# Second SwiGLU: gate and up columns of a group in one PSUM bank, and an earlier load of the mixer's output weights

### What is the reference?

```python
def _swiglu(h, w_in, w_out):
    gate, up = jnp.split(h @ w_in, 2, axis=-1)      # w_in is 1024 x 5632
    return (jax.nn.silu(gate) * up) @ w_out         # w_out is 2816 x 1024

def reference(x, ...):                              # x is 1 x 1024 x 1024, float32
    for l in range(DEPTH):                          # DEPTH = 1
        x = x + 0.5 * _swiglu(_rmsnorm(x, norm_ffn1[l]), w_ffn1_in[l], w_ffn1_out[l])
        x = x + _hybrid_mixer(_rmsnorm(x, norm_mix[l]), w_mix_in[l], ..., w_mix_out[l])
        x = x + 0.5 * _swiglu(_rmsnorm(x, norm_ffn2[l]), w_ffn2_in[l], w_ffn2_out[l])
    return _rmsnorm(x, norm_final)
```

### Which lines change?

The weights of w_ffn2_in are laid out in DRAM so that a tile holds, for half of the 1,024 input features, the 256 gate and the 256 up columns of a group side by side. A group's first tile ("front") and second tile ("back") accumulate into one bank of 512 columns: 12 matmuls each, of 128x512, where there were 24 of 128x256 for gate and 24 for up. The sigmoid and the hidden product wait for the back tile. The bytes loaded and split stay the same. The mixer's output weights wait for `key_ready` 4 instead of 6.

```diff
...
                 if kind == "down":
                     load(base + n, w_out[g])
                 else:
-                    load(base + n, w_in[g + (GROUPS if kind == "up" else 0)])
+                    load(base + n, w_in[2 * g + (kind == "back")])
 
             def load_x_nat(c):
                 sp.dma_start(x_nat[:, c, :], x_in[c * P:(c + 1) * P, :]).then_inc(x_nat_loaded[c // 2], 16)
...
                 at_col += width
             for n in range(EARLY2):
                 load_ffn(N_FFN2, n, w2_in, w2_out)
-            sp.wait_ge(key_ready, 6)
+            sp.wait_ge(key_ready, 4)
             for i, chunk in enumerate(OUT_CHUNKS):
                 sp.dma_start(out_w[i][:, :, :].rearrange("p c d -> p (c d)"), wm_out[chunk // 2])\
                     .then_inc(out_w_loaded[i], 16)
...
 
             for n in range(3 * GROUPS):
                 kind, c = pair_kind(n)
-                if kind == "gate":
+                if kind == "front" and c > 0:
+                    hidden2_hi(c - 1)
+                if kind == "back":
                     sigmoid2(c)
-                    if c > 0:
-                        hidden2_hi(c - 1)
                 if n + AHEAD2 < 3 * GROUPS:
                     split2_hi(n + AHEAD2)
             hidden2_hi(GROUPS - 1)
...
                 dve.wait_ge(sig2_ready, c + 1)
                 link(dve.scalar_tensor_tensor(out=now, in0=ps[:, 4 + s, 0:PAIR], scalar=r_tok[:, 0:1],
                                               in1=sig2[:, s, :], op0=ALU.mult, op1=ALU.mult))
-                dve.wait_ge(up2_ready, c + 1)
-                dve.scalar_tensor_tensor(out=now, in0=ps[:, 2 + s, 0:PAIR], scalar=r_tok[:, 0:1],
+                dve.scalar_tensor_tensor(out=now, in0=ps[:, 4 + s, PAIR:], scalar=r_tok[:, 0:1],
                                          in1=now, op0=ALU.mult, op1=ALU.mult).then_inc(hid2_ready, 1)
 
             def hidden2_lo(c):
...
 
             pe.wait_ge(pt_split, 2 * HEADS)
 
-            def columns2(n, c, bank, ready):
+            def columns2(c, back, ready):
+                n = front_pair(c) + back
                 pe.wait_ge(weights_split, N_FFN2 + n + 1)
                 w = w2_cols[n % RING2]
-                wait(pe, hid2_ready, c - 1)
-                for k in range(KD):
-                    if n == 0:
-                        pe.wait_ge(xg2_split, k + 1)
-                    ins = product(ps[:, bank, 0:PAIR], lambda b, _: xg2[:, b, k, :],
+                if back == 0:
+                    wait(pe, hid2_ready, c - 1)
+                for k in range(KH):
+                    if c == 0:
+                        pe.wait_ge(xg2_split, KH * back + k + 1)
+                    ins = product(ps[:, 4 + c % 2, :], lambda b, _: xg2[:, b, KH * back + k, :],
                                   lambda a, _: w[:, a, k, :], (k,),
-                                  first=k == 0, last=k == KD - 1)
+                                  first=back == 0 and k == 0, last=back == 1 and k == KH - 1)
                 ins.then_inc(ready, 1)
 
             def turn2(c):
...
                     ins.then_inc(down2_ready, 1)
 
             for c in range(GROUPS):
-                columns2(gate_pair(c), c, 4 + c % 2, gate2_ready)
+                columns2(c, 0, front2_ready)
                 if c > 0:
                     turn2(c - 1)
-                columns2(gate_pair(c) + 1, c, 2 + c % 2, up2_ready)
+                columns2(c, 1, back2_ready)
                 if c > 0:
                     down2(c - 1)
             down2(GROUPS - 1)
...
     taps = np.asarray(inputs["conv_w"])[0].reshape(TAPS, 2, P).transpose(2, 1, 0).reshape(P, -1)
     x = np.asarray(inputs["x"])[0]
     def column_tiles(w):
-        return w.reshape(KD, P, -1, PAIR).transpose(2, 1, 0, 3).reshape(-1, P, KD * PAIR)
+        return w.reshape(2, KH, P, 2, GROUPS, PAIR).transpose(4, 0, 2, 1, 3, 5).reshape(-1, P, KD * PAIR)
 
     def row_tiles(w):
         return w.reshape(-1, 2, P, D).transpose(0, 2, 1, 3).reshape(-1, P, 2 * D)
...
```

More of the change, by code:

```diff
@@ L102, with front_pair @@
 SBUF_START, SBUF_END = 16512, 229344
-def gate_pair(g):
+def front_pair(g):
     return 3 * g - 1 if g else 0
@@ L115, in pair_kind @@
     for g in range(GROUPS):
[L116 to L119, removed]
+        if n == front_pair(g):
+            return "front", g
+        if n == front_pair(g) + 1:
+            return "back", g
         if n == down_pair(g):
@@ L268, in trunk @@
         slots2 = (at_h0, at_h1, at_c, xt0, xt0 + 16 * KB)
-        w2_cols = [at(o, "w2_cols%d" % i, [P, 2, KD, PAIR], F32R) for i, o in enumerate(slots2)]
+        w2_cols = [at(o, "w2_cols%d" % i, [P, 2, KH, BANK], F32R) for i, o in enumerate(slots2)]
         w2_rows = [at(o, "w2_rows%d" % i, [P, 2, 2, D], F32R) for i, o in enumerate(slots2)]
@@ L399, in trunk @@
         part_ready = sem("part_ready")
-        gate2_ready, up2_ready, sig2_ready = sem("gate2_ready"), sem("up2_ready"), sem("sig2_ready")
+        front2_ready, back2_ready = sem("front2_ready"), sem("back2_ready")
+        sig2_ready = sem("sig2_ready")
         hid2_ready, hid2_turned = sem("hid2_ready"), sem("hid2_turned")
@@ L999, in split2_hi @@
                     before, g = pair_kind(n - RING2)
-                    act.wait_ge({"gate": gate2_ready, "up": up2_ready, "down": down2_ready}[before],
+                    act.wait_ge({"front": front2_ready, "back": back2_ready, "down": down2_ready}[before],
                                 g + 1)
@@ L1054, in sigmoid2 @@
                     act.wait_ge(hid2_ready, c - 1)
-                act.wait_ge(gate2_ready, c + 1)
+                act.wait_ge(back2_ready, c + 1)
                 act.activation(sig2[:, c % 2, :], ps[:, 4 + c % 2, 0:PAIR], ACT.Sigmoid,
@@ L1710, in _ @@
                 kind, c = pair_kind(n)
-                if kind == "gate" and c > 0:
+                if kind == "front" and c > 0:
                     hidden2_lo(c - 1)
-                if kind == "up":
+                if kind == "back":
                     hidden2(c)
```

### What does the profiler show before the change?

The page is one execution under the profiler, slowest core; times in us unless marked ns, Lnnn a source line. Parts: engine busy times, 40 slices in busy tenths (PEclk is TensorE's granted clock), DMA queues, the critical chain, the costliest instruction groups (busy, mean ns, idle before and its releaser), DMA issues.

```text
span 945.6 us, 12130 instructions; the slowest of 8 cores (939.7 to 945.6 us)
## 1 busy us (share of the span) xinstructions
PE 911.4 (96%) x4712; PEld 777.7 (82%) x4712; DVE 671.6 (71%) x999; ACT 451.2 (48%) x693; POOL 7.3 (1%) x22
## 2 busy tenths in 40 slices
PE   4789999999999999999999999999999999999997
PEld 3788888888888888888787888888889998769996
DVE  3669766766776767666457876777926876889895
ACT  4544443443443443444343444466724634687773
POOL 0000000000000000000000000000100000000000
PEclk8899999999999999999999999999999999999998
DMA  8102331482324213321799323233402430799990
GB/s 270 65 4 98 133 100 67 130 267 71 100 89 146 100 67 125 122 87 56 226 319 319 115 93 119 79 133 112 144 1 90 153 115 1 223 339 345 344 329 22
DMA packets 28584, 135.25 MB, mean 143 GB/s; under 512 B 2576, under 2 KB 2640, under 8 KB 17008
## 3 DMA queue, kind: packets, MB, share of 16 engines
q1 hardware_dynamic: 28032, 133.50, 42.0%
q0 software_dynamic: 352, 0.73, 0.2%
q10 hardware_dynamic: 144, 0.26, 0.1%
HBM read 113.77 MB, written 20.71 MB: 142 GB/s over the span
## 4 chain that ended last, share of the span: by engine, by line
PE 86%; DVE 6%; DMA 4%; ACT 2%; issue 1%; SPq 0%; ACTq 0%; DVEq 0%
PE ps L1744 82%; DMA x_nat<-in_x 1%; DMA raw<-hidden 1%; PE ps L1951 1%; DMA zone<-in_w_out 1%; DVE w_cols L1101 1%; DVE xc_B L1101 1%; DVE op L1101 1%; ACT bt L660 1%; ACT xc_B L660 1%; DVE pt L1101 1%; DVE blocks L1095 1%; PE ps L2015 0%; PE ps L1953 0%; DMA hidden<-blocks 0%
## 5 line engine op out<-in xcount | busy, mean ns | idle before, releaser
L1744 PE MATMUL ps<-xc_B,op 128*128 128x512 f32 (+1 forms) x1008 | 218.4, 373 | 16.6 <-DVE xc_B L1101 16.6
L1744 PE MATMUL ps<-xc_T,op 128*128 128x512 f32 x960 | 224.7, 389 | 2.1 <-ACT part L660 2.0
L1744 PEld LDWEIGHTS ps<-xc_B,op 128*128 128x128 f32 x1008 | 178.7, 192 | 49.1 <-DVE xc_B L1101 17.4
L1744 PEld LDWEIGHTS ps<-xc_T,op 128*128 128x128 f32 x960 | 180.0, 188 | 40.6 <-ACT part L660 3.3
L1744 PE MATMUL ps<-op,op 128*128 128x512 f32 x924 | 210.3, 389 | 0.3 <-DVE op L1101 0.3
L1744 PEld LDWEIGHTS ps<-op,op 128*128 128x128 f32 x924 | 173.2, 188 | 37.2 <-DVE op L1101 1.3
L1101 DVE TENSOR_TENSOR op<-raw,op 128x512 fp32r<-128x512 f32 x205 | 139.4, 686 | 48.3 <-ACT op L660 48.1
L660 ACT ACTIVATE op<-raw 128x512 fp32r<-128x512 f32 x205 | 127.2, 624 | 96.4 <-PE ps L1744 87.0
L660 ACT ACTIVATE part<-ps 128x512 f32<-128x512 f32 x80 | 47.8, 597 | 121.2 <-PE ps L1744 121.2
L660 ACT ACTIVATE op<-zone 128x512 fp32r<-128x512 f32 x77 | 48.6, 631 | 98.8 <-PE ps L1744 93.6
L1101 DVE TENSOR_TENSOR op<-zone,op 128x512 fp32r<-128x512 f32 x77 | 53.0, 689 | 51.1 <-ACT op L660 51.1
(11 more groups left out here) (198 smaller groups left out, 909.9 us busy)
## 6 DMA issues: line engine op xcount, KB each, us to landing
raw<-in_w_in SPq DMA_DIRECT2D x43, 1024.0 KB, 14.0
raw<-hidden SPq DMA_DIRECT2D x14, 1024.0 KB, 4.9
hidden<-blocks SPq DMA_DIRECT2D x11, 1280.0 KB, 6.6
raw<-in_w_out SPq DMA_DIRECT2D x11, 1024.0 KB, 20.8
zone<-in_w_out SPq DMA_DIRECT2D x8, 1024.0 KB, 16.2
raw<-in_wm_in SPq DMA_DIRECT2D x8, 1024.0 KB, 4.9
hidden<-blocks SPq DMA_DIRECT2D x11, 512.0 KB, 2.8
raw<-hidden SPq DMA_DIRECT2D x7, 768.0 KB, 4.1
```

Of the source, the lines that this page charges most:

```text
L1744: ins = pe.matmul(dst, w_of(a, k), x_of(b, k), start=first and k == ks[0] and (a, b) == PASSES[0], stop=last and k == ks[-1] and (a, b) == ...
```

### How fast was the old version?

| | |
|---|---|
| time, median of 3 runs | 947.0 us (946.44 to 947.4) |
| span of the profiled execution | 945.6 us (slowest core; the others 939.7 to 945.5) |
| PE busy over the span | 911.4 us, 96% |
| DVE, ACT busy | 671.6 us (71%), 451.2 us (48%) |
| chain that ended last | PE 86%, DVE 6%, DMA 4%, ACT 2% |
| gate and up matmuls of the second SwiGLU | 528 of 128x256, 67.4 us busy |
| its output-row matmuls | 132 of 128x512, 32.1 us busy |
| split of one weight tile | ACT 1,915 ns, then DVE 2,283 ns |
| four key products of the mixer, ends | 782.6, 790.3, 800.8, 808.1 us |
| 860 to 880 us: busy PE, DVE, ACT, DMA | 20.00, 17.61, 15.00 us, 1.00 |

### What was predicted before the run?

TensorE's matmuls were taken to bound the second SwiGLU. 2.8 to 3.4 us over 11 groups, plus about 0.45 us at the start, less 0.1 to 0.4 us at the end, made 3 to 3.5 us: 943.8 us, range 942.3 to 945.6 us.

### Did it help?

About level: a run takes 0.26% less time than it did.

The kernel takes 944.71 us (median of 11 runs) against 947.0 us before. Its ratio to the kernel before is 0.9974, with a 95% interval of 0.9964 to 0.9984: faster by 1.5 to 3.4 us. Ratios leave out the executions in which a die ran at a lowered clock, and medians hold them, so where the two differ the ratio counts. In the runs of the experiments the kernel before took 947.7 us beside them.

A forecast was written before the change was run, and what follows sets the result against it.

The forecast's parts named there:

- TensorE sets the pace of the stage, and its matmuls are where the time comes from: Second SwiGLU: the chain runs on TensorE's matmuls from 842.4 us to the end of the products, almost nothing between them.
- 0.26 to 0.3 us less in a group: Each of 11 groups: 24 wide matmuls for 48 narrow save 0.26 us, up to 0.3 us; 2.8 to 3.4 us over all.
- The start gains another 0.45 us: First 72 narrow matmuls: they waited about 0.45 us for the splitting of x, which wide matmuls mostly hide.
- the forecast's own spacing: TensorE in the second SwiGLU: 0.120 us for a narrow matmul, at most 0.229 us for a wide one.
- Nothing is lost at the first turn of the hidden block: Start of the second SwiGLU: the forecast counted only the gain of about 0.45 us there and no loss.
- The end loses 0.1 to 0.4 us: Last group: the sigmoid and two VectorE steps follow the back product, half an output product hides them; 0.1 to 0.4 us lost.
- 3 to 3.5 us had been summed: Whole second SwiGLU: the gain over 11 groups with the two edges, start and end, comes to 3 to 3.5 us.
- Alone, the wider matmuls might starve, and the early load prevents it: Weight loads: a group would need 374 GB/s against about 345; the early load gives back some 12 us of transfer.
- VectorE has room for the shorter period: VectorE in each group: 0.77 us idle, more than the 0.3 us that the period shrinks.
- the slower outcome near 950 us: Second SwiGLU: VectorE or the DMA delays splits, stretching each group by 0.5 us, ending near 950 us; slower given 0.05.

### Why was the prediction right, and which terms were off?

The stage below runs from the first transpose of x2 on TensorE to the start of the last 18 output matmuls; a group is one of its 11 rounds, and in each a pair of transposes on TensorE turns the hidden block of the group before.

The main cause: 528 matmuls of 256 columns became 264 of 512, and one wide matmul costs less than two narrow ones. Groups of 48 narrow and 12 wide took 8.49 us, groups of 36 wide take 8.20 us; 8.20 / 36 is 0.228 us for a wide one, which leaves (8.49 - 12 x 0.228) / 48 = 0.120 us for a narrow one, and 24 x (0.240 - 0.228) = 0.29 us a group. Stretches of one kind agree: 24 narrow ones alone took 2.89 us, 12 wide ones 2.75 us. With narrow matmuls in the changed kernel, gate and up in a bank each and all else of it kept, the group was back at 8.71 us with its transposes and the time at 947.77 us (ratio 1.0003); with the wide matmuls and the late load of the output weights the ratio was 0.9971, as good as the whole change's 0.9974.

- **TensorE sets the pace of the stage, and its matmuls are where the time comes from: right.** The chain lies on TensorE for all but the two edges, and the stage got 2.52 us shorter (93.87 to 91.35), which is the ratio of 0.9974 (2.5 of 947.0 us).
- **0.26 to 0.3 us less in a group: right.** It measured 0.29 us (8.71 to 8.42, with the transposes). The weight loads of TensorE point the same way: for the narrow matmuls they were busy 65.3 of the 67.4 us of the matmuls, for the wide ones 48.7 of 64.2. That a narrow matmul is bound by its weight load was not tested by itself. The Trainium skill (TensorE: Matmul & The Clock Gate, "Back-to-back issue gap") gives the spacing of single matmuls at full clock as N / 2.4 + 2.5 ns, 109.2 ns for 256 and 215.8 ns for 512 columns. By that formula, as an estimate, a group would gain only 24 x 2.5 = 60 ns. The trace has 120 and 228 ns and 290 ns a group, and the trace decides.
- **The start gains another 0.45 us, as wide matmuls, slower for each part of x, hide the splitting of x: mis-sized, and the reason was the layout.** The first 72 narrow matmuls took 9.19 us; the forecast's own spacing makes them 8.64, so its wait was 0.55 us, not 0.45. The first 36 wide ones took 8.44 us, 0.75 us less: 1.5 groups' worth of width is 1.5 x 0.29 = 0.43 us, and 0.32 us are left for the edge. With narrow matmuls in the new layout the first 72 took 8.86 us, also 0.33 us less than 9.19: there gate and up both use each part of x as it comes, and the width is not needed for it.
- **Nothing is lost at the first turn of the hidden block: wrong, a step that the forecast left out.** The first sigmoid, which now waits for the second tile, had come to stand behind a 1.9 us weight split on ScalarE. TensorE stood 0.21 us for it, and the pair of transposes took 0.44 instead of 0.22 us. With that sigmoid put ahead of the split both were gone, and the stage fell by another 0.54 us, to 90.81 us.
- **The end loses 0.1 to 0.4 us: the mechanism right, one term missing.** The last sigmoid starts only when the last back tile is done (928.82 us); with two VectorE steps of 0.49 us and the hand-overs the hidden block is ready 1.7 us later, and half an output product hides only part of that. TensorE stood 0.38 us, inside the forecast. The two transposes, with nothing left in front to overlap, took 0.44 instead of 0.22 us, which was not in it: 0.6 us in all. The account is 11 x 0.29 + 0.32 - 0.43 - 0.60 = 2.5 us, where 3 to 3.5 us had been summed: the two turns are what is missing.
- **Alone, the wider matmuls might starve, and the early load prevents it: not so at this size.** With the output weights loaded late again, the stage took 91.38 us, within 0.05 us of the change's. The DMA was full, and from 912 us on, 21 us before the end of the stage, splits on ScalarE waited for loads by 0.46, 0.69 and 0.57 us. So the lead of the ten raw buffers, with 374 GB/s wanted against 345 delivered, was used up shortly before the loads ended near 920 us. The split tiles were still about 4 us ahead of their use, and TensorE lost nothing. The early load alone, in the kernel before, gave a ratio of 0.9996 (0.9987 to 1.0005). It is margin.
- **VectorE has room for the shorter period: right.** Its idle time of a group fell from 0.77 to 0.37 us and stayed above zero, so the slower outcome near 950 us, with splits that stretch each group, did not come. By that number, as an estimate, a further cut of 0.4 us in TensorE's work per group would reach it.

### What carries over to other kernels?

When the stationary operand is the same for two products, lay their weights side by side and move the widest block that a bank takes: the gain is the difference between two narrow spacings and one wide, read from the profile, times their number. Merging makes the first consumer wait for both halves, so look at the first and the last round, where nothing hides that wait, and at what stands ahead of the consumer in its queue. A transfer rate that is short of what a stage demands does not bind until the lead of the buffers is used up, raw and split ones together: compare the sum of the shortfall over the stage with that lead. And a gain at an edge may belong to the layout and not to the width: here the same 0.33 us at the start came with narrow matmuls too.

### What did the runs show of the hardware that was not expected?

- A pair of 128x128 transposes costs 0.22 us in the chain between matmuls and 0.44 us after a pause of TensorE of 0.2 to 0.4 us, at a granted clock of 1.00 over the stage. In the stream the pair lasts 0.38 us from its first start to its last end, but overlaps its neighbours. The pause costs its own length and this overlap.
- At a granted clock of 1.00, a 128x256 matmul was spaced at 120 ns and a 128x512 at 228 ns, with a new stationary operand each time: half the columns saved 47% of the time, not 50%.
- In the kernel before, the DMA moved 346 GB/s from 842 to 920 us. Issuing 4 MB of other loads some 19 us earlier, ahead of the stage, let the weights land in 10.4 instead of 20.0 us and changed the stage by at most 0.02 us on any core.
